# Rates, first keys and first pages loaded and computed in the attention stage; a new order of solve, page steps and recurrence

## What was changed

The tiles and semaphores that both stages use become one object that lives across them. The attention's queues load and clear what the delta rule starts with: rates' logits, keys of five chunks, q, state, page table and the first three page groups; its engines compute the rates and cumulated decays in between their own steps. In the delta rule's list, ten chunks are scored ahead of the solve for eleven, one page step precedes the solve for nine, 15 page steps stand in the solve for 31, four stand ahead of the first joining, and the rest are spread over the recurrence. The second group's 31 columns are VectorE's, one after each old, v_new and update step, and no longer GpSimd's.

```diff
--- before.py
+++ after.py
+class Ahead:       # SBUF tiles and semaphores held over attention and delta rule
+    def __init__(self, nc, name):
...
+        self.key = st.sb("key", [P, 5, GH, P])
+        self.q = st.sb("q", [P, 4, GH, P])
+        self.ba = st.sb("ba", [P, ALL, BA])
...
+        self.kvp = st.sb("kvp", [P, NBUF, GP, NC * PAGE + SBW])
...
@@ prompt_attention, sync queue (after the last load_v) @@
+            sync.dma_start(ah.ba[:, 0:NCH], vb_dram[0:SEQ, SBW:].rearrange("(j p) c -> p j c", p=P)).then_inc(ah.ba_in, 16)
+            for dst, of in ((ah.rate, src["rate"]), (ah.out_w, src["out_w"]), (ah.same_block, src["same_block"])):
+                sync.dma_start(dst[:], of).then_inc(ah.const_in, 16)
+            sync.wait_ge(rows_cleared, 1)
+            sync.dma_start(ah.ba[0:TS, NCH], vb_dram[SEQ:, SBW:]).then_inc(ah.ba_in, 16)
...
+            sync.dma_start(ah.pages[:], src["pages"]).then_inc(ah.table_in, 16)
+            sync.dma_start(ah.page_row[:], src["page_rows"]).then_inc(ah.table_in, 16)
+            for s, at in enumerate((slice(WQ, WIN), slice(0, HALO))):
+                sync.dma_start(ah.qn[:, s], by_chunk(win_dram[Q0 * P:(Q0 + NC) * P, at])).then_inc(ah.qn_in, 16)
+            for c in range(NC):
+                sync.dma_start(ah.bias_rows[c * 32:c * 32 + C2], src["bias_rows"][c * C2:(c + 1) * C2]).then_inc(ah.bias_in, 16)
+            sync.wait_ge(early_cleared, 1)
+            sync.dma_start(ah.key[:, 4, :, 0:TS], by_chunk(src["kv"][:, SEQ:T])[:, 0:2 * H:2]).then_inc(ah.key_in[4], 16)
+            sync.dma_start(ah.q[:, 0, :, 0:TS], by_chunk(src["q"][:, WQ:WIN])).then_inc(ah.q_in[0], 16)
+            sync.dma_start(ah.state[:, 1], src["state"].rearrange("h k v -> k h v")).then_inc(ah.state_in, 16)
+            for j in range(4):
+                sync.dma_start(ah.key[:, j], by_chunk(src["kv"][:, j * P:(j + 1) * P])[:, 0:2 * H:2]).then_inc(ah.key_in[j], 16)
@@ prompt_attention, GpSimd @@
+            pool.memset(ah.bias_rows[:], 0.0)
+            pool.memset(ah.ba[:, NCH], 0.0)
+            pool.drain()
+            pool.sem_inc(rows_cleared, 1)
+            for m in (ah.kvp[:, 0, 0], ah.key[:, 4], ah.q[:], ah.state[:, 0]):
+                pool.memset(m, 0.0)
+            pool.drain()
+            pool.sem_inc(early_cleared, 1)
+            pool.wait_ge(k_in[1], 16 * 4)
+            groups = page_groups()
+            load_group(pool, ah, 0, groups[0][1], k_dram, vb_dram, src["pool"])
+            pool.wait_ge(indexed, 1)
+            for x in range(1, NBUF):
+                load_group(pool, ah, x, groups[x][1], k_dram, vb_dram, src["pool"])
@@ prompt_attention, TensorE @@
+            def sum_rates():
+                pe.wait_ge(rates_set, 1)
+                pe.wait_ge(bias_set, 1)
+                pe.matmul(sums(0), consts["upto"][:], flat(ah.g), start=True, stop=True, skip_group_check=True)
+                pe.matmul(sums(1), ah.ones[:], flat(ah.g), start=False, stop=True, skip_group_check=True).then_inc(gc_summed, 1)
+
...
+                if s == RATE0 + 5:
+                    sum_rates()
@@ prompt_attention, ScalarE (rates_a: 4 activations, b: 2, c: 2, d: 3, all [P, 17, 4]) @@
+                if s == RATE0 + 1:
+                    rates_a()
+                if s == RATE0 + 2:
+                    rates_b()
+                if s == RATE0 + 3:
+                    rates_c()
+                if s == RATE0 + 8:
+                    rates_d()
@@ prompt_attention, VectorE (the operations are those taken out of the delta rule below) @@
+                if s == 4:
+                    masks()
+                if s == RATE0:
+                    rates_a()
+                if s == RATE0 + 2:
+                    place_pages()
+                if s == RATE0 + 4:
+                    rates_b()
+                if s == RATE0 + 6:
+                    rates_c()
+                if s == RATE0 + 10:
+                    rates_d()
@@ page loads, one function for both stages @@
+def load_group(pool, ahead, x, group, k_dram, vb_dram, pool_dram):
+    b = x % NBUF
+    for p, (kind, n) in enumerate(group):
+        at = slice(n * P, (n + 1) * P)
+        if kind == "pool":
+            pool.indirect_dma_start(ahead.kvp[:, b, p], None, pool_dram,
+                                    bass.IndirectOffsetOnAxis(ap=ahead.index[:, n:n + 1], axis=0)).then_inc(ahead.page_in[b], 16)
+        elif kind == "new":
+            pool.dma_start(ahead.kp[:, b, p].rearrange("d (c k) -> d c k", c=NC)[:, :, 0:TS], by_chunk(k_dram[:, SEQ:])
+                           ).then_inc(ahead.page_in[b], 16)
+            pool.dma_start(ahead.vp[0:TS, b, p], vb_dram[SEQ:, 0:SBW]).then_inc(ahead.page_in[b], 16)
+        else:
+            pool.dma_start(ahead.kp[:, b, p].rearrange("d (c k) -> d c k", c=NC), by_chunk(k_dram[:, at])
+                           ).then_inc(ahead.page_in[b], 16)
+            pool.dma_start(ahead.vp[:, b, p], vb_dram[at, 0:SBW]).then_inc(ahead.page_in[b], 16)
@@ delta_and_pages, order of the steps (before: EARLY, AHEAD = GROUP + 3, 2; SOLVE_AFTER = 10) @@
+    EARLY = GROUP + 2
     STEPS = [("decay", ORDER[0])]
 
     def score_steps(i):
@@ -1099,14 +1307,13 @@
 
     for i in range(EARLY):
         STEPS += score_steps(i)
-        if i >= AHEAD:
-            STEPS.append(page_steps.pop(0))
-    STEPS.append(("solve_new", 0))
+    STEPS += [page_steps.pop(0), ("solve_new", 0)]
     for c in range(BLK - 1):
         STEPS.append(("solve", c))
-        if c % 4 == 3 and EARLY + c // 4 < ALL:
+        if c % 4 == 0 and EARLY + c // 4 < ALL:
             STEPS += score_steps(EARLY + c // 4)
-        STEPS.append(page_steps.pop(0))
+        elif c % 2:
+            STEPS.append(page_steps.pop(0))
     STEPS += [("turn_k", SAMPLE), ("turn_v", SAMPLE)]
     rest = []
     for i, j in enumerate(ORDER):
@@ -1114,11 +1321,18 @@
         rest += [("old0", j)] + ([("join64", j)] if i else []) + [("old1", j)] + now("turn_k") + [("v_new0", j)] + now("half32")
         rest += [("v_new1", j)] + now("turn_v") + now("join32") + [("update0", j), ("update1", j)] + now("half64")
         rest += [("norm_out", j), ("turn_out", j)] if has_out(j) else []
-    npages = len(page_steps)
+    left = list(range(BLK - 1))
+    first = rest.index(("half32", 0))
     for n, step in enumerate(rest):
+        if n == first:
+            STEPS += [page_steps.pop(0) for _ in range(4)]
+            npages = len(page_steps)
         STEPS.append(step)
-        while page_steps and (npages - len(page_steps)) * len(rest) < (n + 1) * npages:
+        if step[0] in ("old0", "old1", "v_new0", "v_new1", "update0", "update1") and left:
+            STEPS.append(("solve_1", left.pop(0)))
+        while n >= first and page_steps and (npages - len(page_steps)) * (len(rest) - first) < (n + 1 - first) * npages:
             STEPS.append(page_steps.pop(0))
+    assert not page_steps
@@ delta_and_pages, GpSimd @@
-            load_pages(0)
-            pool.wait_ge(indexed, 1)
-            load_pages(1)
-            for s in (key[:, 4], kv[:, 4], q[:]):
-                pool.memset(s, 0.0)
-            load_pages(2)
-            for s in (y_s[:], y2[:], yt32[:], y[:]):
+            for s in (kv[:, 4], y_s[:], y2[:], yt32[:], y[:]):
                 pool.memset(s, 0.0)
...
-            left = list(range(BLK - 1))
-            def solve_on(n):
-                for c in left[:n]:
-                    rest = BLK - 1 - c
-                    t = part_1[:, 0:(c + 1) * rest].rearrange("p (c i) -> p c i", i=rest)
-                    inv, low = x[:, 1], blk[:, 1]
-                    pool.tensor_tensor(t, inv[:, 0:c + 1, c:c + 1].to_broadcast([P, c + 1, rest]),
-                                       low[:, c + 1:BLK, c].rearrange("p (a i) -> p a i", a=1).to_broadcast([P, c + 1, rest]),
-                                       ALU.mult)
-                    pool.drain()
-                    ins = pool.tensor_tensor(inv[:, 0:c + 1, c + 1:BLK], inv[:, 0:c + 1, c + 1:BLK], t, ALU.subtract)
-                    if c == BLK - 2:
-                        ins.then_inc(solve_done_1, 1)
-                    pool.drain()
-                del left[:n]
-            pool.wait_ge(const_set, 1)
-            for n in range(3, NPG):
-                load_pages(n)
-                if n == SOLVE_AFTER:
-                    pool.wait_ge(block_in[1], 16)
-                if n >= SOLVE_AFTER:
-                    solve_on(8)
+            for n in range(NBUF, NPG):
+                pool.wait_ge(used, n - NBUF + 1)
+                load_group(pool, ah, n, GROUPS[n][1], k_dram, vb_dram, pool_dram)

@@ delta_and_pages, TensorE: the waits for const_in, rates_set, state_in and the two sums of g are taken out @@
@@ delta_and_pages, ScalarE: the 11 activations of the rates are taken out @@
@@ delta_and_pages, VectorE: taken out are the rates (15 operations), the masks, the clears of state, ba and bias_rows @@
+                if step == "solve_1":
+                    if j == 0:
```

(117 more changed lines are left out.)

166 lines of the change are left out of this document (54 added, 112 removed).

## The computation

```python
def stick_breaking_attention(q, k, v, bias, q_offset):      # z = q.k/sqrt(D) + b_h
    log_1m = where(mask, log_sigmoid(-z), 0)                # mask: key before query
    log_rest = cumsum(log_1m, reverse) - log_1m
    a = where(mask, exp(log_sigmoid(z) + log_rest), 0)      # out = a @ v
def gated_delta_rule(q, k, v, g, beta, state):              # by chunks of tokens
    g_cum = cumsum(g)
    decay = exp(where(causal, g_cum[:, None] - g_cum[None], -inf))
    m = where(strict, (k * beta) @ k.T * decay, 0)
    t_inv = triangular_solve(m + eye, eye)
    u = t_inv @ (v * beta);  w = t_inv @ (k * beta * exp(g_cum))
    qk = where(causal, q @ k.T * decay, 0)
    def step(s, chunk):
        v_new = u - w @ s
        o = (q * exp(g)) @ s + qk @ v_new
        s = s * exp(g_last) + (k * exp(g_last - g)).T @ v_new
# layer 0: rms_norm, one projection, q|k|v convolved + silu, q and k l2-normed
beta = sigmoid(g_b);  g = -exp(a_log) * softplus(g_a + dt_bias)
out = concat([o_a * silu(sb_z), rms_norm(o_b) * silu(g_z)]) @ w_out
# layer 1: y = W_out(silu(z) * B * conv3(C * u)); then a final rms_norm
# the sample group: past keys and values gathered from a paged pool (64 pages of 128)
```

## The kernel as it stood

| | |
|---|---|
| time, median of 3 runs | 1235.05 us (1230.21 to 1236.57) |
| the profiled execution: its time, its span | 1232.4 us, 1230.6 us |
| spans of the 8 cores | 1202.9 to 1230.6 us |
| TensorE, VectorE, ScalarE, GpSimd busy over the span | 1026.9, 636.5, 510.0, 223.5 us |
| 520 to 640 us: TensorE, VectorE, ScalarE | 110.8, 99.5, 95.3 of 120 us |
| 660 to 680 us: TensorE, VectorE, DMA share | 0.0, 6.6 of 20 us, 0.74 |
| 700 to 820 us: TensorE, VectorE, GpSimd | 83.0, 57.7, 41.7 of 120 us; DMA share 0.68 to 0.80 by slice |
| 820 to 900 us: TensorE, VectorE, GpSimd | 58.5, 28.1, 47.7 of 80 us; DMA share 0.53 to 0.56 |
| 900 to 1020 us: TensorE, VectorE, GpSimd | 110.9, 50.4, 17.8 of 120 us; DMA share 0.22 to 0.70 |
| TensorE's five kinds of page products, 640 to 1020 us | 27.6 + 22.5 + 13.9 + 13.5 + 13.3 = 90.8 us |

### Its profile

The page is one execution under the profiler, slowest core; times in us unless marked ns, Lnnn a source line. Parts: engine busy times, 40 slices in busy tenths (PEclk is TensorE's granted clock), DMA queues, the critical chain, the costliest instruction groups (busy, mean ns, idle before and its releaser), DMA issues. The chain is left out here.

```text
span 1230.6 us, 19066 instructions; the slowest of 8 cores (1202.9 to 1230.6 us)
## 1 busy us (share of the span) xinstructions
PE 1026.9 (83%) x7208; PEld 886.7 (72%) x7208; DVE 636.5 (52%) x1449; ACT 510.0 (41%) x1044; POOL 223.5 (18%) x249
## 2 busy tenths in 40 slices
PE   3999999999999993799990867748789984689996
PEld 3999999999999993444430745536667874689996
DVE  4652106737447772688873335714334432456763
ACT  3663112503415262587871422334334452344443
POOL 3892000110000100000005023436622100000000
PEclk8999999999999997799995887969889998799999
DMA  6553212250430424900005486783477511835541
GB/s 155 132 149 101 71 57 57 65 137 18 133 91 18 130 73 117 263 19 1 10 1 154 90 217 197 229 247 111 123 235 206 140 56 37 284 114 173 171 155 37
DMA packets 135501, 146.83 MB, mean 119 GB/s; under 512 B 50746, under 2 KB 111706, under 8 KB 134386
## 3 DMA queue, kind: packets, MB, share of 16 engines
q1 hardware_dynamic: 122066, 103.08, 30.1%
q0 software_dynamic: 11520, 40.93, 10.2%
q10 hardware_dynamic: 1824, 1.60, 0.5%
HBM read 120.49 MB, written 25.09 MB: 118 GB/s over the span
## 5 line engine op out<-in xcount | busy, mean ns | idle before, releaser
L496 PE MATMUL proj_acc<-proj_xh,proj_w_hi 128*128 128x412 f32 (+2 forms) x608 | 206.8, 340 | 7.4 <-DVE proj_w_lo L443 7.4
L498 PE MATMUL proj_acc<-proj_xh,proj_w_lo 128*128 128x412 f32 (+2 forms) x608 | 205.8, 338 | 0.0
L497 PE MATMUL proj_acc<-proj_xl,proj_w_hi 128*128 128x412 f32 (+2 forms) x608 | 205.6, 338 | 0.0
L496 PEld LDWEIGHTS proj_acc<-proj_xh,proj_w_hi 128*128 128x128 f32 x608 | 115.6, 190 | 8.5 <-issue 8.0
L497 PEld LDWEIGHTS proj_acc<-proj_xl,proj_w_hi 128*128 128x128 f32 x608 | 115.5, 190 | 0.6
L498 PEld LDWEIGHTS proj_acc<-proj_xh,proj_w_lo 128*128 128x128 f32 x608 | 115.4, 190 | 0.2
L483 PE MATMUL proj_acc<-proj_r_hi,proj_xh 128*128 128x260 f32 x272 | 80.3, 295 | 22.2 <-DVE proj_xl L628 16.8
L443 POOL TENSOR_TENSOR proj_w_lo<-proj_w_raw,proj_w_hi 128x512 fp32r<-128x512 f32 x24 | 32.6, 1379 | 314.0 <-ACT proj_w_hi L566 314.0
L1391 POOL DMA_INDIRECT gdn_kvp<-in_pool,gdn_index x64 | 61.5, 961 | 142.7 <-PE gdn_pout L1507 127.8
L142 DVE SCALAR_TENSOR_TENSOR proj_y<-proj_x,proj_par,proj_y 128x412 f32<-128x412 f32 (+1 forms) x120 | 81.8, 682 | 9.0
L566 ACT CAST proj_w_hi<-proj_w_raw 128x512 fp32r<-128x512 f32 x56 | 31.8, 615 | 130.9 <-PE proj_acc L498 116.0
(11 more groups left out here) (316 smaller groups left out, 2251.0 us busy)
## 6 DMA issues: line engine op xcount, KB each, us to landing
finish_w_raw<-in_w_finish SPq DMA_DIRECT2D x48, 512.0 KB, 3.5
tmp_gdn_kv<-proj_y SPq DMA_DIRECT2D x8, 1028.0 KB, 5.5
proj_x_raw<-in_x SPq DMA_DIRECT2D x16, 512.0 KB, 5.1
gdn_kv<-tmp_gdn_kv SPq DMA_DIRECT2D x16, 512.0 KB, 6.2
proj_w_raw<-in_w_proj SPq DMA_DIRECT2D x15, 512.0 KB, 5.4
proj_w_raw<-in_w_gdn SPq DMA_DIRECT2D x12, 512.0 KB, 4.8
out_vb<-proj_ring SPq DMA_DIRECT2D x32, 130.0 KB, 2.0
pattn_v<-out_vb SPq DMA_DIRECT2D x16, 256.0 KB, 7.3
```

What stands on the lines that cost most here:

```text
L496: pe.matmul(out, w_hi[:, b, c], xh[:, c, cols], start=(c == 0), stop=False)
L497: pe.matmul(out, w_hi[:, b, c], xl[:, c, cols], start=False, stop=False)
L498: mm = pe.matmul(out, w_lo[:, b, c], xh[:, c, cols], start=False, stop=(c == KC - 1))
```

## On the chip

The kernel now needs 3.9% less time.

The kernel with the change took 0.9605 of the time of the kernel before (95% interval 0.950 to 0.971): 1180.8 and 1189.6 us against about 1234. Some runs of any of these kernels are disturbed, with one die at a lower clock, and stand outside all ratios here; of this kernel's four runs it was two.

What follows compares the result with a forecast made beforehand. Bounds in turn: setup with TensorE idle, solve columns queued behind page steps waiting for pages, recurrence mostly TensorE's. Terms 25 + 41 - 26 + 4 + 5 - 8 - 6 = 35 us won: 1200 us expected, range 1176 to 1223.

Steps and rivals of the forecast that it cites:

- The setup: Between the attention's last product and the delta rule's first matmul: most of 28 us goes, 25 us won.
- The shorter solve with its scorings: Ahead of the recurrence: scorings, blocks' trip through memory and solve end near 737 instead of 803 us, another 41 us won.
- the wait for the stored solution: Before the recurrence: the first of the page groups moved there covers 4 us of this wait.
- The attention: Attention stage: about 25 added small operations and GpSimd's loads, with VectorE and ScalarE already mostly busy, cost 6 us.
- six page groups: Moved into the recurrence, as 40 page steps before it become 16; about 4.4 us of TensorE each, 26 us lost.
- VectorE's columns of the second group's solve: In the recurrence, on the chain old, e, v_new, state: 25 us of VectorE and its drains, priced at 8 us lost.
- idle time filled: Between 820 and 900 us: moved page groups fill perhaps 5 of TensorE's idle 22 us, 5 us won.
- The other way that the forecast named: Recurrence: solve columns delay e and state, bunched page loads starve TensorE; 44 us lost, about 1244 us; chance of slower 0.04.

## Looking back

### Why the prediction came out right, and which steps were wrong

The time was predicted at 1200 us, 35 won, with a range from 1176 to 1223; measured against about 1234 the kernel took 0.9605, some 1185 us. The direction and the range held, but the sum was 14 us short. One term was 20 us too dear and another 5 us too generous, so it is in part luck that the total fell well inside the range.

The setup was to give 25 us. It gave 29.3: between the attention's last product and the delta rule's first decay matmul 32.8 us became 3.5 (medians over the cores, as all that follows). With the work beside the attention alone the stage ended 25.0 us earlier, the attention's own growth being paid.

The shorter solve with its scorings was to end 41 us earlier beyond that, and the wait for the stored solution to shrink by 4. Three of the page steps that the forecast priced in the recurrence, 3 us, stand ahead of the first joining of solved blocks, so the stretches up to there should have shrunk by 42. They shrank by 10.8 (to the solve's first column) and 26.2 us (on to the joining), 37 in all. The columns themselves ended at 745 us, 3 us later than forecast once the attention's own growth is taken off. The wait was the wrong step: TensorE's wait for the stored solution didn't shrink but grew, from 9.7 to 13.1 us.

The attention was to pay 6 us for the added operations and loads. It paid 8.2 in the kernel after, 4 to 8 in the kernels that have them. Which of them does it wasn't tried.

The recurrence (from that joining on) was to give back 26 us for six page groups and 8 for VectorE's columns of the second group's solve, less 5 for idle time filled; without the three page steps ahead of the joining, 26 in all. It gave back 6.4. The step that failed is the move of the 31 columns from GpSimd to VectorE: it was priced as a cost of 8 us, and what it gives GpSimd's page loads was left at nothing. With the old order of the steps and the work beside the attention in place, the move made the recurrence 8.7 us shorter (212.6 to 203.9). In the new order it made it 25 us shorter: with the columns put back on GpSimd and nothing else changed the kernel took 0.981 of the kernel before instead of 0.9605, and the recurrence 243.7 us instead of 218.7, in which TensorE waited 19.7 us for pages instead of 1.5.

The page groups cost what VectorE's solve lets them cost. The 21 page steps that went into the recurrence were priced at 23 us less the 5 of idle time. They cost 14.8 us with VectorE solving the second group (203.9 to 218.7) and 31.1 with GpSimd solving it (212.6 to 243.7). The other way that the forecast named, page loads bunched in the recurrence and TensorE starved by 2.6 us a group, didn't come: the waits for pages fell from 8.0 to 1.5 us. It comes when GpSimd solves, a condition that the forecast didn't name.

The kernel before showed the mechanism in GpSimd's own rows, though GpSimd was busy for only 18% of its span:

```profile
818.83 0.97 POOL L1391 DMA_INDIRECT gdn_kvp<-in_pool,gdn_index  x1 [0.78 <-issue]
...
822.48 0.94 POOL L1391 DMA_INDIRECT gdn_kvp<-in_pool,gdn_index  x1 [0.27 <-issue]
823.44 0.66 POOL L1422 TENSOR_TENSOR gdn_part<-gdn_x,gdn_blk 128x207 f32<-128x207 f32 x1
829.79 0.59 POOL L1426 TENSOR_TENSOR gdn_x<-gdn_x,gdn_part 128x207 f32<-128x207 f32 x1 [5.69 <-issue]
...
841.55 0.73 POOL L1426 TENSOR_TENSOR gdn_x<-gdn_x,gdn_part 128x256 f32<-128x256 f32 x1
843.06 0.97 POOL L1391 DMA_INDIRECT gdn_kvp<-in_pool,gdn_index  x1 [0.78 <-issue]
```

There the next group's loads come 0.8 us after the last column, 24 us after the group before had begun to load. That kernel mostly bore it, as it took a page group only every 16 to 22 us between 840 and 935 us; TensorE waited 6.0 us for the pages of a later turn:

```profile
878.96 1.93 PE L1482 MATMUL gdn_zq<-gdn_kvp,gdn_qb 128*32 128x512 f32 x8 [5.99 <-DMA gdn_kvp<-in_pool,gdn_index]
```

Of TensorE's 22 us of idle time between 820 and 900 us, of which the prediction gave 5 back, some 10 were waits for pages and 6 the end of the wait for the stored solution. With five page groups more in the recurrence, TensorE takes one every 12.7 us, and GpSimd's turns of 18 to 23 us (with the columns put back on it) no longer do.

VectorE's columns on the chain of the recurrence were priced at 8 us. By TensorE's waits for VectorE they cost about 3: 3.4 us in the kernel after, 0.2 with the columns on GpSimd. A column takes about 1.1 us of VectorE, and it is put behind the step that TensorE waits for; that page matmuls cover the next one was argued and not tried by itself.

So the main causes of the measured outcome are two of about equal size: the setup that leaves the path (25 us at the end of the stage), and order and solver together (27 us, from the kernel that has them without the work ahead). The order by itself brings 2 us while GpSimd solves, within the noise, and 12 when VectorE does: moving page groups into the recurrence pays only when the recurrence gets its pages in time.

### What to carry to other kernels

Look at the engine that issues the loads as at a queue, not as at a busy share: find the time from one buffer's issue to the next and set it against the time in which the consumer takes one. Work put on that engine is free only as long as the turn stays under the consumer's. Smaller portions don't help where each of them stands behind loads with a drain that lasts until they have landed: four idle columns a turn in place of eight, on a scratch tile, shortened the turn only from 22.2 to 16.5 us, made twice as many turns, and the recurrence lost 29 us where it had lost 26. Steps moved from a stretch that waits into one that computes cost more if that one is starved by something else (31 us for 15 here), so look there first.

### What the runs showed of the hardware

A drain on GpSimd right behind its DMA issues lasts until what they load has landed. In the kernel before, the next operation began 0.27 to 0.28 us after the landing of the group's last page, in all ten turns for which the trace has the landing; it came 4.5 to 7.9 us after the operation before it had ended. Drains between two of GpSimd's columns cost little: the next operation mostly began 0.14 us later, and 0.45 at most.

VectorE's operations on SBUF tiles are held by GpSimd's operations that they meet. With GpSimd doing the same column operations on a scratch tile (idle columns) beside VectorE's, a multiplication of 128x231 took 0.87 us for 0.57 without, and VectorE's operations took 7 us more per core in all.

In the setup of the kernel before, an operation of VectorE on 68 columns took 5.04 us on core 7, and ended 0.05 us after the last of a row of GpSimd's clears:

```profile
667.86 5.04 DVE L1759 TENSOR_SCALAR gdn_beta<-gdn_beta 128x68 f32<-128x68 f32 x1 [1.71 <-ACT gdn_tmp L1627]
668.48 0.54 POOL L1409 MEMSET gdn_y_s<- 128x512 f32 x1
...
672.51 0.33 POOL L1411 MEMSET gdn_r<- 128x256 f32 x1
```

On core 1 of the same execution it came ahead of the clears and took 0.20 us, beside GpSimd's issue of a page load:

```profile
660.49 0.20 DVE L1759 TENSOR_SCALAR gdn_beta<-gdn_beta 128x68 f32<-128x68 f32 x1 [1.71 <-ACT gdn_tmp L1627]
660.59 0.94 POOL L1391 DMA_INDIRECT gdn_kvp<-in_pool,gdn_index  x1 [0.27 <-issue]
```

All eight cores agree: it met the clears on four, took 2.5 to 5.0 us there and ended 0.05 us after the last of them, and took 0.20 us on the four others. Beside the attention, where GpSimd issued page loads and cleared nothing, it took 0.19 to 0.24 us. So it is the clears that hold VectorE, and not the issuing of loads. The setup's end wasn't set by this: TensorE was released by the load of the state, which came last. But that load was issued by the sync queue 1.3 us after the end of GpSimd's last clear on every core, so GpSimd's work did stand in the setup's path.

TensorE's clock made the waits dearer: over 820 to 860 us the granted clock was 0.77 with eight idle columns behind each of GpSimd's page loads and 1.00 in the kernel after, which by the two levels of 1.2 and 2.4 GHz is about half of the stretch at the lower one against none. With the columns back on GpSimd, the eight score matmuls of a page group took 1.93 us behind each wait of 6 us and more for pages, and 1.06 where TensorE hadn't waited.
